# Where ScalarE loads its function tables, one split moved, and smaller first loads, in a fused transformer block on 8 cores

## The diff under test

Four things are done. In ScalarE's list the tables of the sigmoids (stick-breaking part), of Ln and Exp together (ahead of the second norm's squares) and of Silu (behind the third norm) are loaded by hand; all other table loads by hand stay. The split of unit 42 goes behind the copy of the first half of the turned queries (`turned_queries(0)`). The first loads are cut finer: `x` in six parts and the first weight unit in three, with their splits and TensorE's waits to match. SyncE waits for the end of the first two column blocks (`f1`) before it issues the loads of unit 2 and on.

```diff
--- before.py
+++ after.py
@@ -97,12 +97,12 @@
 V_ALL = 48
 C_IDENT, C_NEGM, C_MASK = 0, 128, 256
 C_ALL = C_MASK + (LEVELS + 1) * P
-X_PARTS = [(0, 1), (1, 2), (2, 4), (4, 6), (6, 8)]
-FIRST = D // 2
-X_PART_OF = (0, 1, 2, 2, 3, 3, 4, 4)
+X_PARTS = [(0, 1), (1, 2), (2, 3), (3, 4), (4, 6), (6, 8)]
+X_PART_OF = (0, 1, 2, 3, 4, 4, 5, 5)
+FIRST = [(0, D // 2), (D // 2, D), (D, 2 * D)]
 
 SEMS = """
-vec_in ident_in negm_in mask_in x0_in x1_in x2_in x3_in x4_in raw0_in raw1_in raw2_in raw3_in raw4_in raw5_in raw6_in raw7_in raw8_in raw9_in raw10_in raw11_in raw12_in raw13_in raw14_in first_in hi_first lo_first
+vec_in ident_in negm_in mask_in x0_in x1_in x2_in x3_in x4_in x5_in raw0_in raw1_in raw2_in raw3_in raw4_in raw5_in raw6_in raw7_in raw8_in raw9_in raw10_in raw11_in raw12_in raw13_in raw14_in first0_in first1_in hi_first lo_first
 xown_in gfin_in
 hi_act hi_dve lo_dve linear_done half_done dve_chain act_chain ones_made
 lb_diff lb_exp x_hi x_lo x_sq_made x_sq norm0_pe r_ready rtok_ready
@@ -217,7 +217,7 @@
             return ps[:, b:b + 2, :].rearrange("p a b -> p (a b)")
 
         raw_in = [sem[f"raw{i}_in"] for i in range(15)]
-        x_in = [sem[f"x{i}_in"] for i in range(5)]
+        x_in = [sem[f"x{i}_in"] for i in range(6)]
 
         def raw_arrived(e, u):
             e.wait_ge(raw_in[RAW_SLOT[u]], 16 * sum(1 for v in range(u + 1) if RAW_SLOT[v] == RAW_SLOT[u]))
@@ -262,11 +262,12 @@
 
             for i, (k0, k1) in enumerate(X_PARTS):
                 sp.dma_start(x_raw[:, k0:k1], xT[:, k0:k1]).then_inc(x_in[i], 16)
-                if i == 0:
-                    sp.dma_start(raw[0][:, 0:FIRST], weights[0, :, 0:FIRST]).then_inc(sem["first_in"], 16)
-                if i == 1:
-                    sp.dma_start(raw[0][:, FIRST:], weights[0, :, FIRST:]).then_inc(raw_in[0], 16)
+                if i < 3:
+                    c0, c1 = FIRST[i]
+                    sp.dma_start(raw[0][:, c0:c1], weights[0, :, c0:c1])\
+                      .then_inc(raw_in[0] if i == 2 else sem[f"first{i}_in"], 16)
             load(1)
+            sp.wait_ge(sem["linear_done"], TICK["f1"])
             for u in range(2, UNITS):
                 v = previous_user(RAW_SLOT, u)
                 if v == U_MEM:
@@ -369,10 +370,11 @@
                 return columns(U_F, h, X_hi, X_lo, halves(F_BANK[h]), k0, k1, ready=None if h else "x_lo")
 
 
-            pe.wait_ge(sem["hi_first"], 1)
-            pe.wait_ge(sem["lo_first"], 1)
             for k in range(KT):
-                if k == 2:
+                if k in (0, 2):
+                    pe.wait_ge(sem["hi_first"], k // 2 + 1)
+                    pe.wait_ge(sem["lo_first"], k // 2 + 1)
+                elif k == 4:
                     begin(U_F)
                 for h in range(2):
                     mm = first_forget(h, k, k + 1)
@@ -850,10 +852,17 @@
                                          ALU.mult, ALU.subtract).then_inc(sem["x_lo"], 1)
 
             dve.wait_ge(sem["vec_in"], 16)
+            def first_lo(i):
+                c0, c1 = FIRST[i]
+                if i == 2:
+                    hi_made(dve, 0)
+                else:
+                    dve.wait_ge(sem["hi_first"], i + 1)
+                dve.tensor_tensor(W_lo[0][:, c0:c1], raw[0][:, c0:c1], W_hi[0][:, c0:c1].bitcast(F32), ALU.subtract)\
+                   .then_inc(sem["lo_dve" if i == 2 else "lo_first"], 1)
+
             input_lo(0)
-            dve.wait_ge(sem["hi_first"], 1)
-            dve.tensor_tensor(W_lo[0][:, 0:FIRST], raw[0][:, 0:FIRST], W_hi[0][:, 0:FIRST].bitcast(F32), ALU.subtract)\
-               .then_inc(sem["lo_first"], 1)
+            first_lo(0)
             l0, l1 = vec[:, V_LB0:V_LB0 + 4], vec[:, V_LB1:V_LB1 + 4]
             link(dve.tensor_tensor(lb[:, 0], l0, l1, ALU.max))
             link(dve.tensor_tensor(lb[:, 1], l0, lb[:, 0], ALU.subtract))
@@ -868,10 +877,8 @@
 
             for k in range(1, KT):
                 input_lo(k)
-                if k == 1:
-                    hi_made(dve, 0)
-                    dve.tensor_tensor(W_lo[0][:, FIRST:], raw[0][:, FIRST:], W_hi[0][:, FIRST:].bitcast(F32), ALU.subtract)\
-                       .then_inc(sem["lo_dve"], 1)
+                if k < 3:
+                    first_lo(k)
                 if k >= 4:
                     add_square(k - 3)
             split_hi(1)
@@ -1334,12 +1341,13 @@
             for k in range(KT):
                 act.wait_ge(x_in[X_PART_OF[k]], 16)
                 f(X_hi[:, k], x_raw[:, k], scale=vec[:, V_MIX + k:V_MIX + k + 1]).then_inc(sem["x_hi"], 1)
-                if k == 0:
-                    act.wait_ge(sem["first_in"], 16)
-                    f(W_hi[0][:, 0:FIRST], raw[0][:, 0:FIRST]).then_inc(sem["hi_first"], 1)
-                if k == 1:
-                    raw_arrived(act, 0)
-                    f(W_hi[0][:, FIRST:], raw[0][:, FIRST:]).then_inc(sem["hi_act"], 1)
+                if k < 3:
+                    c0, c1 = FIRST[k]
+                    if k == 2:
+                        raw_arrived(act, 0)
+                    else:
+                        act.wait_ge(sem[f"first{k}_in"], 16)
+                    f(W_hi[0][:, c0:c1], raw[0][:, c0:c1]).then_inc(sem["hi_act" if k == 2 else "hi_first"], 1)
                 if k >= 2:
                     square(k - 2)
             square(KT - 2)
@@ -1504,6 +1512,7 @@
             act.wait_ge(sem["m_sum_pe"], 1)
             rsqrt_mean(Rm[:], ps[:, 0, 0:M], D, "rm_ready")
             rsqrt_mean(rmem, ps[:, 1, 0:2], D, "rmem_ready")
+            act.preload_act_table_set("sigmoid_and_others")
             lo_made(act, 22)
             stick_gates(0)
             stick_gates(1)
@@ -1576,6 +1585,7 @@
             split_hi(37)
             split_hi(38)
             split_hi(39)
+            act.preload_act_table_set(LOG_EXP)
             squares("x1_made", 0, 1)
             turned_hi("x1T", x1T_hi, 0, V_XATTN)
             squares("x1_made", 1, 1)
@@ -1583,7 +1593,6 @@
             norm(1)
             split_hi(40)
             split_hi(41)
-            split_hi(42)
 
             def turned_queries(p):
                 act.wait_ge(sem["qxT_pe"], p + 1)
@@ -1613,6 +1622,7 @@
                         .then_inc(sem["oT_hi"], 1)
 
             turned_queries(0)
+            split_hi(42)
             softmax_exp(0)
             split_hi(43)
             turned_queries(1)
@@ -1636,6 +1646,7 @@
             squares("x2_made", 0, 2)
             squares("x2_made", 1, 2)
             norm(2)
+            act.preload_act_table_set("silu_and_others")
 
 
             def silu(j):
```

## The computation

```python
h = rms_norm(x, g_mix)
q_a, f_a, i_a, o_a, q_b, k_b, v_b = jnp.split(h @ w_in, IN_OFFSETS, axis=-1)
y_a = hgrn2_mixer(q_a, f_a, i_a, o_a, lb, g_hgrn)      # sigmoid, log, cumulative sums, exp, rms_norm, silu
y_b = stick_breaking_mixer(q_b, k_b, v_b)              # sigmoid of the scores, products over the keys
gate_a, gate_b = jnp.split(jax.nn.sigmoid(h @ w_gate), 2, axis=-1)
merged = gate_a * (y_a @ w_proj_a) + gate_b * (y_b @ w_proj_b)
x = x + merged @ w_out
x = x + cross_attention(rms_norm(x, g_xattn), rms_norm(mem, g_mem), w_xq, w_xkv, w_xo)   # softmax: exp
x = x + swiglu(rms_norm(x, g_ffn), w_ffn_in, w_ffn_out)                                  # silu
return rms_norm(x, g_final)
# rms_norm(x, g) = x * rsqrt(mean(x * x) + EPS) * g
```

## The kernel as it stood

| | us |
|---|---|
| time, median of 3 (lowest to highest) | 511.64 (511.56 to 511.82) |
| the profiled execution's own time | 511.71 |
| its span on the slowest core (core 6) | 509.9 |
| spans of the 8 cores | 506.3 to 509.9 |
| TensorE matmul busy, core 6 | 486.2 (95%) |
| VectorE busy | 342.5 (67%) |
| ScalarE busy | 283.6 (56%) |
| mean granted TensorE clock of the cores | 0.943 to 0.952 |

### One profiled run, no edit

The page is one execution under the profiler, slowest core; times in us unless marked ns, Lnnn a source line. Parts: engine busy times, 40 slices in busy tenths (PEclk is TensorE's granted clock), DMA queues, the critical chain, the costliest instruction groups (busy, mean ns, idle before and its releaser), DMA issues.

```text
span 509.9 us, 6031 instructions; the slowest of 8 cores (506.3 to 509.9 us)
## 1 busy us (share of the span) xinstructions
PE 486.2 (95%) x2368; PEld 408.3 (80%) x2368; DVE 342.5 (67%) x344; ACT 283.6 (56%) x319; POOL 0.2 (0%) x4
## 2 busy tenths in 40 slices
PE   1999999999999999999999999999999989999995
PEld 1787888888888888887898999677787768888884
DVE  2795982325886437376857695997655887787783
ACT  3845555244775223555524563778555986666653
POOL 0000000000000000000000000000000000000000
PEclk9989999999888999999999989989899978888999
DMA  8970620725974002220012499889966999999101
GB/s 211 339 228 18 166 82 16 233 84 174 299 216 136 0 1 83 84 82 0 13 72 82 131 320 343 280 263 339 316 192 197 299 339 341 345 341 352 57 1 42
DMA packets 13564, 90.72 MB, mean 178 GB/s; under 512 B 1632, under 2 KB 1888, under 8 KB 3040
## 3 DMA queue, kind: packets, MB, share of 16 engines
q1 hardware_dynamic: 12816, 88.63, 54.2%
q10 hardware_dynamic: 720, 1.70, 1.2%
HBM read 89.81 MB, written 0.52 MB: 177 GB/s over the span
## 4 chain that ended last, share of the span: by engine, by line
PE 81%; DVE 9%; ACT 5%; issue 3%; DMA 1%; SPq 0%; DVEq 0%; ACTq 0%
PE ps L344 47%; PE ps L331 16%; PE ps L788 6%; DVE W_lo L838 3%; PE ps L566 2%; ACT W_hi L1298 2%; DVE el L1084 1%; PE ps L459 1%; DMA x_raw<-x_t 1%; PE ps L488 1%; DVE Kb L841 1%; PE ps L555 1%; PE ps L357 1%; ACT Kb L1298 1%; PE ps L716 1%
## 5 line engine op out<-in xcount | busy, mean ns | idle before, releaser
L838 DVE TENSOR_TENSOR W_lo<-raw,W_hi 128x2048 fp32r<-128x2048 f32 x78 | 176.7, 2285 | 46.9 <-ACT W_hi L1298 46.0
L1298 ACT ACTIVATE W_hi<-raw 128x2048 fp32r<-128x2048 f32 (+1 forms) x77 | 144.6, 1891 | 62.7 <-PE ps L344 51.9
L344 PE MATMUL ps<-W_hi,X_hi 128*128 128x512 f32 x184 | 75.0, 408 | 0.0
L344 PE MATMUL ps<-W_hi,X_lo 128*128 128x512 f32 x184 | 73.4, 399 | 0.0
L344 PE MATMUL ps<-W_lo,X_hi 128*128 128x512 f32 x184 | 73.2, 398 | 0.0
L331 PE MATMUL ps<-X_hi,W_hi 128*128 128x512 f32 x128 | 42.1, 411 | 10.8 <-DVE W_lo L855 10.7
L344 PEld LDWEIGHTS ps<-W_hi,X_lo 128*128 128x128 f32 x184 | 35.7, 194 | 7.7
L344 PEld LDWEIGHTS ps<-W_lo,X_hi 128*128 128x128 f32 x184 | 35.7, 194 | 6.9
L344 PEld LDWEIGHTS ps<-W_hi,X_hi 128*128 128x128 f32 x184 | 35.8, 194 | 6.8
L331 PE MATMUL ps<-X_lo,W_hi 128*128 128x512 f32 x128 | 40.7, 400 | 0.0
L331 PE MATMUL ps<-X_hi,W_lo 128*128 128x512 f32 x128 | 40.6, 399 | 0.0
(11 more groups left out here) (229 smaller groups left out, 801.5 us busy)
## 6 DMA issues: line engine op xcount, KB each, us to landing
raw<-weights SPq DMA_DIRECT2D x79, 1024.0 KB, 10.2
x_raw<-x_t SPq DMA_DIRECT2D x3, 1024.0 KB, 14.1
x_raw<-x_t SPq DMA_DIRECT2D x2, 512.0 KB, 7.1
raw<-weights SPq DMA_DIRECT2D x1, 768.0 KB, 9.8
mask<-constants ACTq DMA_DIRECT2D x1, 512.0 KB, 5.8
X<-x_own ACTq DMA_DIRECT2D x1, 512.0 KB, 9.8
gfin<-g_final_rows ACTq DMA_DIRECT2D x1, 512.0 KB, 14.2
out_own<-X SPq DMA_DIRECT2D x2, 256.0 KB, 2.2
```

What stands on the lines that cost most here:

```text
L344: mm = pe.matmul(bank, a(kx + k), w, start=(first and k == 0 and n == 0), stop=(last and k == 3 and n == 2), skip_group_check=True)
L838: dve.tensor_tensor(W_lo[s][:], raw[RAW_SLOT[u]][:], W_hi[s][:].bitcast(F32), ALU.subtract).then_inc(sem["lo_dve"], 1)
L1298: return act.activation(dst, src, func, **kw)
```

## A guess before measuring

TensorE, busy 95% of the span, was taken to bound the kernel, so only closed gaps of TensorE's count. The terms 1.1 + 0.6 + 1.0 + 1.0 + 0.4 summed to 4.1 us, giving 507.5 us, range 505.3 to 509.8.

## Timing with the edit

The kernel needs nearly the same time, 0.39% less.

The change makes the kernel a little faster: 510.28 us (median of 11 runs, 508.38 to 529.44) against 511.76 us of the kernel before (median of 11, 510.82 to 513.18) on the same chip. The ratio is 0.9961, 95% interval 0.9948 to 0.9974, so about 2.0 us are gained, not 4.1. The profiled execution took 509.93 us, with a span of 508.1 us on core 7, which ended last; before it was core 6 with 509.9 us.

What follows compares the result with a forecast made beforehand.

Steps and rivals of the forecast that it cites:

- a way to end slower: Closed gaps lower TensorE's clock and delayed loads fall into a full-clock stretch: 4.1 us given back and 1.2 more, 512.8 us; slower 0.04.
- The gap at the feed-forward's start: TensorE waits 2.2 us for the first hidden block; with its table loaded ahead, Silu starts about 1.1 us sooner: 1.1 gained.
- The clock behind this gap: Matmuls behind the feed-forward gap run at clock 0.60; half the gap may avoid that, worth up to 1.5 us, 0.6 counted.
- Stick-breaking: The sigmoid table load is in the chain ending TensorE's waits of 0.7 and 0.5 us; loaded ahead, 1.0 of 1.2 gained.
- Queries: Two norm table loads and unit 42's split delay the copy TensorE awaits 1.0 us; without them, 1.0 us gained.
- Start: x's third eighth arrives alone instead of in a pair, closing a gap of about 0.5 us: 0.4 us gained.
- The loads that are held back until the first blocks are done: They only shift traffic; the clock is 0.90 while the first blocks run, and what is gained there is lost later: 0.

## Afterwards

### Why the prediction was partly wrong

The prediction was 507.5 us (505.3 to 509.8); measured were 510.28 us, 2.0 us (0.39%) under the kernel before instead of 4.1. The direction was right, and so was the way in which the table loads act. The main cause of the gain is the tables: with the table loads and the moved split alone, and nothing of the start, the kernel took 491.6 us against 498.0 on a chip at full clock (its cores at full clock 489.0 against 494.4 in the mean), and with the start's part alone it stayed the same (ratio 0.9995, 0.9973 to 1.0017). The main cause that the gain came out so small is the clock that the chip of the first measurement (the first chip below) grants: the same two kernels, side by side on a chip at full clock, took 492.02 and 497.58 us, 1.1% instead of 0.39%.

The step that failed is the clock's. The sum added 0.6 us for a low clock that would go with the gap at the feed-forward's start, and put nothing for a lower clock in return, which it named only as a way to end slower. Behind that gap the mean over the first chip's cores lost 0.6 us instead, and 0.6 us were gained only at full clock.

Step by step:

- The gap at the feed-forward's start, predicted 1.1 us: 2.0 us on the first chip and 2.0 us at full clock, since the wait fell from 2.2 to 0.3 us and from 2.4 to 0.6. Not only the Silu load left the path; the two loads of the norm ahead of it were gone also, so that ScalarE was done with its splits in time for Silu. This term was too small, and the error helped the forecast.
- The clock behind this gap, predicted 0.6 us gained: right at full clock, where four of eight cores ran at half speed for about 3 us behind the gap before and none after (0.6 us in the mean). On the first chip five cores did so before and none after. But all eight cores also had 4 to 9 us at full clock between 412 and 426 us before, with 0.81 on both sides, and none after: core 7 ran at 0.95 of full clock in the 12 us behind the gap before, and at 0.81 after. The three cores without the half speed lost 1.0 to 1.6 us by it. That the idle time had brought this full clock fits, but isn't shown: each trace is one execution, and between other low stretches such pieces stand where TensorE never waits.
- Stick-breaking, predicted 1.0 us: measured 1.0 us on both chips, in part by luck. The prediction put two waits, 0.7 and 0.5 us, down to the sigmoid table. Only the first went, with 0.2 us around it (the matmul behind the wait took 0.39 us instead of 0.47). The wait of 0.5 us for the split keys is there in every trace in which this part ran at full clock, with the table loaded ahead and without.
- Queries, predicted 1.0 us: 0.9 us on the first chip, 1.5 us at full clock. On four of the first chip's cores TensorE ran at about 0.81 there (core 0: 0.82 from 340 to 355 us), its own matmuls took so long that it didn't wait for the copy before either, and those cores gained 0.2 to 0.8 us, the others 1.0 to 1.6. The moved split, to which the prediction gave a share, is worth nothing: with the tables of Ln, Exp and Silu alone, and the split in its old place, TensorE's wait of 1.3 us for the copy was gone all the same, and the stretch took 11.2 us as it does with the split moved.
- Start, predicted 0.4 us: 0. Ahead of the third column block TensorE idled 1.3, 0.9 and 0.1 us on three of the first chip's cores before and on none after, and in the mean of the eight it was 0.56 us ahead there. It had lost that when the sums of squares were needed. They come from VectorE's own list, which ended them at 37.4 us on core 0 before and after alike, so TensorE now waits there for 0.7 us. The prediction looked for the next wait of the same matmuls and not for the next meeting with another chain.
- The loads that are held back until the first blocks are done, predicted 0: right at full clock, where the change without the hold took the same (ratio to the kernel before 0.9870, with the hold and on another chip 0.9890, each within 0.003). On the first chip it wasn't run.
- The metric is the slowest core. On cores 6 and 7 of the first chip the time lost to the clock, span times (1 - granted clock), rose from 28.6 and 27.5 us to 30.9 and 32.5 us; on the other six it fell a little (26.9 us in the mean before, 26.6 after). Core 7 lost 2.3 us between the sums of squares and the stick-breaking scores alone, with low stretches there that it didn't have before. So the pair that gained least set the end, and it is one of these two cores in each of the ten executions compared. The mean core won 2.7 us, the slowest 1.8.

Two things stay open. One is why just this pair gets more low clock with the change. Core 7 has about 3 us at half speed at 52 us, near the held-back loads, but the hold isn't needed for it: on a third chip the kernel before with the three table loads alone, without the hold and the finer start, has the same on both cores of the same pair. In each of these three cases it came behind the 16 one-column matmuls of the sums of squares, run in a stretch at 0.81; on three other cores it didn't come behind them. Core 7 of that kernel:

```profile
52.96 2.17 PE L392 MATMUL ps<-ones,SQ 128*128 128x1 f32 x16
...
55.20:58.20 3.00, 3.00 (x8) 2.33 (x9) 3.00 (x7) 1.06 (x1) 0.00 (x0) 0.50 0.28 63
```

The other is how the lost part divides on that third chip, where every core has low stretches of about 160 us and like cores gain 2.3 us instead of 5.2 us, with no lower mean clock than before (0.9104 against 0.9107). In its traces of the changed kernels TensorE waits neither for the copy nor for the first hidden block, so slower matmuls may leave less wait to close; no trace of the kernel before on this chip tests that.

The Trainium skill's page "TensorE: Matmul & The Clock Gate", section "Seeing it yourself", tells of a peak-current limiter that takes a whole die to 13/16 of the clock once three of its cores run dense matmuls, and holds it while the load lasts. The level agrees with the 0.81 of these traces. That it takes the whole die and holds for the load's duration doesn't: in executions on two chips all eight cores had a mean clock of 0.99 and more with the same matmuls, on the third chip cores 4 and 7 of one die differ, 505.1 us at 0.937 against 525.0 us at 0.881, and core 4 there is back at 1.00 from 452 us, with TensorE busy for 46.96 of the next 48 us.

### What to carry to other kernels

Ask of every table load whether it sits between the last matmul of a stage and the function that the next stage waits for: moved into idle time ahead, or saved, it closes most or all of the gap (here 1.0, 1.5 and 2.0 us at full clock, where one, two and three loads of 1.28 us stood in the way), and the work that it had held up comes sooner too. A stage fed earlier gains nothing if TensorE meets another chain, here the sums of squares, before the next bottleneck. And when TensorE is busy 95% of the time on all cores, a sum of closed gaps doesn't give the time until the granted clock is known: the same change was worth 5.5 us at full clock and 2.0 and 3.3 us on two chips with stretches at 0.81, so give the range a part for it.

### What the runs showed of the hardware

- The granted clock under the same kernel differs by chip. The kernel before took 497.6 us on one chip (clock 0.99 and more), 511.8 us on the first (0.943 to 0.952) and about 531.5 us on the third (0.88 to 0.94). Low stretches are shared by pairs of cores: on the third chip the full change has 0.884 and 0.884 on cores 0 and 1, 0.940 and 0.938 on 2 and 3.
- A table load took 1.28 us each time, whatever the table, as the Trainium skill's page "ScalarE: Activation LUTs", section "What ACT_TABLE_LOAD costs", has it. The page adds a drain of 1.38 us to each switch. No such pause shows in these rows: on core 7 of the kernel before at full clock the split ended at 402.31, the load ran from 402.33 to 403.61, and Silu began at 403.62.
- Waits of TensorE of 1.7 to 2.4 us were followed by about 3 us at half clock on five of eight cores (first chip), four of eight and five of eight (two chips at full clock), waits of up to 0.6 us at the same place on none. Half clock also came without any wait: on three of the six cores that ran the 16 one-column matmuls of the sums of squares (2.17 us) in a stretch at 0.81, right behind these.
